# A bound at the last token on the gathers of the routed experts' rows

## What was changed

Each gather gets a bound, `NT * P - 1`: 767 in layer 0 and 511 in layer 1, the last token's row. Rows whose index lies above it are skipped without an error, and their places in the 128-row tile keep what an earlier gather (or, at first, an earlier use of the buffer) left there. The rows' indices, the scatters and all that TensorE, VectorE and ScalarE compute stay as they are.

```diff
             def gather(dst, u, done):
                 pool.sem_inc(S("pool_starts"), 1)
                 pool.indirect_dma_start(out=dst, out_offset=None, in_=f_d[l][:, :],
-                                        in_offset=bass.IndirectOffsetOnAxis(ap=idxg[:, u:u + 1], axis=0)).then_inc(done, 16)
+                                        in_offset=bass.IndirectOffsetOnAxis(ap=idxg[:, u:u + 1], axis=0),
+                                        bounds_check=NT * P - 1, oob_is_err=False).then_inc(done, 16)
```

## What the kernel has to compute

```python
gates, eidx = top 8 of 64 experts per token      # 768 tokens in layer 0, 512 in layer 1
buf  = rows of tok, sorted by expert, each expert's list padded to whole blocks
out  = (silu(buf @ w_gate[e]) * (buf @ w_up[e])) @ w_down[e]
y    = segment_sum(out * gate, token) + shared_expert(tok)
```

## Where the time went without the edit

| | before |
|---|---|
| time, median of 3 | 3294.6 us |
| time of the profiled execution | 3294.72 us |
| its span | 3292.9 us |
| PE busy | 2568.7 us (78%) |
| DVE busy | 1222.9 us (37%) |
| ACT busy | 555.6 us (17%) |
| POOL busy | 472.9 us (14%) |
| bytes moved | 702.90 MB, mean 213 GB/s |
| queue q1 (weights), share of 16 engines | 546.76 MB, 42.9% |
| queue q0 (GpSimd), share of 16 engines | 155.34 MB, 18.4% |
| chain: PE / DMA / DVE | 52% / 22% / 15% |
| of the chain, the gathers | 10% |

### One profiled run, no edit

One profiled execution on the slowest core, in us unless ns is written; L12 is line 12 of the kernel. 1 busy time (PEld: TensorE's weight loads), 2 busy tenths in 40 slices (PEclk: granted clock), 3 DMA queues, 4 the chain that ended last, 5 costly groups with the idle time before them and its releaser, 6 DMA issues.

```text
span 3292.9 us, 36879 instructions
## 1 busy us (share of the span) xinstructions
PE 2568.7 (78%) x11661; PEld 1142.1 (35%) x11662; DVE 1222.9 (37%) x3076; ACT 555.6 (17%) x908; POOL 472.9 (14%) x392
## 2 busy tenths in 40 slices
PE   7889999989999999998655730277779999966663
PEld 1444444544333333333211330264343333322221
DVE  1223332423333333333224899871242323311113
ACT  1112322211111111111111330020111111111111
POOL 0000000012122222122110049100001221211110
PEclk9999999999999999999787775688889999988786
DMA  8600001464677799999997410035074799999997
GB/s 315 210 0 0 0 0 49 189 239 86 199 258 250 242 347 316 341 305 347 361 333 303 132 34 0 17 68 153 25 289 135 258 349 311 348 369 367 363 368 262
DMA packets 167981, 702.90 MB, mean 213 GB/s; under 512 B 19062, under 2 KB 43126, under 8 KB 117498
## 3 DMA queue, kind: packets, MB, share of 16 engines
q1 hardware_dynamic: 125456, 546.76, 42.9%
q0 software_dynamic: 42464, 155.34, 18.4%
HBM read 594.99 MB, written 102.86 MB: 212 GB/s over the span
## 4 chain that ended last, share of the span: by engine, by line
PE 52%; DMA 22%; DVE 15%; issue 5%; SPq 4%; ACT 1%; DVEq 0%; POOL 0%; POOLq 0%; ACTq 0%
PE ps L692 17%; DMA sb_rows<-scratch_f,sb_idxg 10%; PE ps L677 8%; DMA sb_ring<-w_up 7%; PE ps L240 5%; PE ps L818 3%; PE ps L960 3%; PE ps L831 2%; PE ps L892 2%; PE ps L849 2%; PE ps L930 2%; PE ps L929 2%; DMA sb_ring<-scratch_acc 1%; PE ps L935 1%; SPq L442 1%
## 5 line engine op out<-in xcount | busy, mean ns | idle before, releaser
L692 PE MATMUL ps<-sb_ring,sb_work 128*64 128x512 f32 x3904 | 891.2, 610 | 169.3 <-DMA sb_ring<-w_up 164.2
L692 PEld LDWEIGHTS ps<-sb_ring,sb_work 128*64 128x64 f32 x3904 | 293.5, 141 | 747.4 <-issue 746.2
L677 PE MATMUL ps<-sb_ring,sb_work 128*64 128x512 f32 x1952 | 450.3, 603 | 4.0 <-issue 2.8
L1364 DVE TENSOR_TENSOR sb_work<-sb_work,ps 128x256 f32<-128x256 f32 x122 | 51.3, 421 | 823.6 <-ACT sb_work L1036 823.6
L1736 POOL DMA_INDIRECT sb_rows<-scratch_f,sb_idxg x126 | 123.1, 977 | 1275.3 <-DVE sb_gateg L1325 1255.6
L1741 POOL DMA_INDIRECT scratch_acc<-sb_work,sb_idxs x122 | 199.0, 1631 | 168.3 <-DVE sb_work L1351 158.1
L677 PEld LDWEIGHTS ps<-sb_ring,sb_work 128*64 128x64 f32 x1952 | 130.8, 138 | 233.0 <-issue 218.8
L1036 ACT ACTIVATE sb_work<-ps 128x256 f32<-128x256 f32 x122 | 46.7, 383 | 958.2 <-PE ps L692 958.2
L240 PE MATMUL ps<-sb_ident,sb_rows 128*128 128x128 f32 x992 | 144.7, 290 | 63.7 <-DMA sb_rows<-scratch_f,sb_idxg 63.6
L772 PE MATMUL ps<-sb_ring 128*16 128x112 f32 x64 | 14.9, 327 | 209.0 <-DVEq L1578 209.0
L1749 POOL TENSOR_TENSOR sb_work<-sb_work,sb_rows 128x256 f32<-128x256 f32 x10 | 7.6, 761 | 1085.8 <-ACT sb_rows L1002 1085.8
(11 more groups left out here) (364 smaller groups left out, 2837.8 us busy)
## 6 DMA issues: line engine op xcount, KB each, us to landing
sb_ring<-w_gate SPq DMA_DIRECT2D x128, 1024.0 KB, 9.4
sb_ring<-w_up SPq DMA_DIRECT2D x128, 1024.0 KB, 13.6
sb_ring<-w_down SPq DMA_DIRECT2D x128, 1024.0 KB, 12.8
sb_ring<-ada_w SPq DMA_DIRECT2D x12, 2048.0 KB, 9.7
sb_ring<-ada_w POOLq DMA_DIRECT2D x12, 2048.0 KB, 17.0
sb_ring<-scratch_acc SPq DMA_DIRECT2D x30, 512.0 KB, 14.7
sb_rows<-scratch_mod SPq DMA_DIRECT2D x18, 512.0 KB, 9.6
sb_ring<-w_glu SPq DMA_DIRECT2D x4, 2048.0 KB, 21.9
```

Of the source, the lines that this page charges most:

```text
L677: mm = nc.tensor.matmul(PS[h * HB:(h + 1) * HB, 4 + half, :], HHT[u][:, j, h * HB:(h + 1) * HB], dn_rhs(2 * u + h, j, half), start=j == 0, ...
L692: mm = nc.tensor.matmul(PS[h * HB:(h + 1) * HB, 2 + u, :], XT[u][:, j, h * HB:(h + 1) * HB], gu_rhs(2 * u + h, j), start=j == 0, stop=j == ...
```

## Measured

Change in run time: +0.37%.

The kernel with the bound takes 3307.3 us, the median of 13 runs, beside 3294.6 us before: ratio 1.0037, 95% interval 1.0024 to 1.0051. It is slower by 12.7 us, though it moves 24.1 MB less. The profiled execution after took 3318.14 us, 11 above its median, so its trace shows the loss larger than it is as a rule (23.4 us between the two spans). Ratios leave out the one execution that lies far apart, 5514.7 us with the weight DMAs started later; all others lie within 1% of their median.

The account below looks back on a forecast made before the run. Layer 0 was taken as nearly full on TensorE, otherwise mostly waiting for gathers; late layer 1 as DMA-limited. Regaining 25 to 30 us of waits and 16 us of DMA, about 40 of 3294.6 together, gave 3255 us, range 3215 to 3305.

Parts of the forecast that it names:

- The gather lies in every turn, and TensorE waits for it 63.6 us: Routed-expert stages: one gather in every turn of index, gather and transposes; TensorE's waits for gathered rows total 63.6 us.
- A third fewer rows, so a gather lands after 5.5 to 6.5 us instead of 7.5, and 25 to 30 us of waits come back: Gathers: 37% fewer bytes, landing in 5.5 to 6.5 us, clearing waits averaging 1.7 us; 25 to 30 of 63.6 us regained.
- A few tenths of a us for the comparison; GpSimd has room: GpSimd: a comparison per index inside the gather's 971 ns instruction adds a few tenths of a us; GpSimd has room.
- Layer 1's end is limited by weights, so 5.8 MB less give 16 us: Late layer 1, DMA engines the limit (share 0.96): 37% of 15.7 MB gathered, 5.8 MB, saves 16 us at 355 GB/s.
- The way to the other side: Gathers: index-by-index check adds about 1 us each, landing time fixed; waits grow some 30 us, to 3325 us; slower: 0.19.

## Looking back

### Why the prediction was wrong

The prediction was 3255 us with a range of 3215 to 3305 us, and faster with 0.68. Measured were 3307.3 us, 0.37% slower. The main cause: the comparison makes every gather start about 62 ns later and its instruction last 54 ns longer, and in the three units of a change of quad (when the weights of the next four experts are asked for, so that gathers run beside weight DMAs) this makes TensorE wait longer and brings its clock to the lower level more often. With all indices compared and no row skipped the kernel took 3331.4 us, 37.6 us more than before; without a bound but with the gathers started 79 ns later it took 3324.2 us, 30 us more.

- **"The gather lies in every turn, and TensorE waits for it 63.6 us": right.** But a turn (index, gather, transposes) in which the gather runs alone takes 11.96 us with and without the bound, because such a gather lands after 4.2 us and TensorE is ready for it only after 7.45. The waits belong to gathers beside weight DMAs: 52.7 of the 63.6 us to the first and second gather of the 18 changes of quad that have three such gathers, which take 8.5 to 9.8 us.
- **"A third fewer rows, so a gather lands after 5.5 to 6.5 us instead of 7.5, and 25 to 30 us of waits come back": this step failed, twice.** First, the mean of 37% is not what the critical gathers skip. An expert's first 64 tokens fill the first unit of its quad, and rows are missing in the last ones; the weight DMAs come with the change of quad, and its first two gathers, the ones that TensorE had waited for, skip about 0 and 1 of 128 rows. The gathers that run alone and skip rows land earlier (4.22 to 3.27 us), but they had time to spare. Second, beside weight DMAs a gather's time is for the most part not its bytes. The third gather of a change of quad skips about 58 of 128 rows and yet went from 7.21 to 8.29 us, and TensorE, which had never waited for it, now waited 18.3 us in all; with all its rows fetched under the same comparison it took 8.80 us. With next to no rows fetched in layer 1 the three gathers of its changes of quad still took 8.08, 7.63 and 6.92 us instead of 9.05, 8.95 and 7.33. In place of 25 to 30 us less, waits rose from 63.6 to 80.1 us.
- **"A few tenths of a us for the comparison; GpSimd has room": the size was if anything too high (62 and 54 ns), and its effect was left at next to nothing.** It is latency in the turn, not load on GpSimd. In one change of quad the first gather went from 8.7 to 9.4 us. TensorE then idled 1.91 instead of 1.14 us, and its granted clock fell to a mean of 0.76 over the next 7 us, where it had been 1.00. Between 750 and 1550 us the clock fell so 10 times, before 2 times. The down products, the same work, took 465.1 instead of 450.3 us. The Trainium skill, "TensorE: Matmul & The Clock Gate", Part 1, says that the throttled state is the default and activity releases it. The trace agrees in kind, as the clock fell behind a wait; yet an idle time of 2.74 us shortly after left the clock at 1.00, so the length of one wait does not decide it alone.
- **"Layer 1's end is limited by weights, so 5.8 MB less give 16 us": right in direction, smaller.** The last 18 units of layer 1 went from 360.9 to 351.3 us and the last 6 of layer 0 from 121.0 to 118.1 us. The first of these also fell to 355.1 us where no row was skipped, so up to 6 us of it may not be the bytes'. With the bound on layer 1 alone, the gain of these units and the loss of the others there cancelled (3294.0 us).
- **The way to the other side was named (a check of about 1 us in each gather while the landing time is fixed cost and not bytes, to 3325 us), but that cost was too high.** It took a tenth of it, 62 and 54 ns. Its second half, that the landing time is not bytes, holds for most of the time of a gather beside weight DMAs.

Why 60 ns become up to a microsecond is shown only in part. Before, the first packet of a gather comes 1.7 us after its start when it runs alone and 4.1 us in the first two gathers of a change of quad, and its packets then mix with those of the weights. In the third gather it came after 2.6 us on the mean before, and after 3.4 us with the bound (packets counted in the order of issue). SyncE issues a w_down DMA 655 ns behind this gather before and 590 ns behind it with the bound. The Trainium skill, "DMA: Bandwidth & Descriptors", Queues, rings and completion order, says that a DMA engine goes round-robin between the queues with work, a packet at a time; the trace agrees as far as both queues move at once. That relative timing is what counts is shown: with the bound kept and the weight DMAs also started some 80 ns later the kernel took 3296.6 us, and with the index ready earlier by reordering VectorE's small operations 3281.1 us (w_down then follows by 643 and 717 ns). Neither of the two was run without the bound, so how much each gives by itself is open, and so is what happens in a single DMA engine.

### What to carry to other kernels

Before counting a saving in bytes, ask which of the transfers are waited for, whether the saving falls on those, and whether their time is bytes; here half of it fell on gathers that ran alone, and beside other traffic even a gather of no rows took 7 to 8 us. An option that costs tens of nanoseconds on the issuing engine is latency in every turn, and where a transfer is issued within a microsecond of rival traffic, compare both orders and both delays, since the kernel with the bound was no longer slower once the gather started earlier. A transfer that lands just in time, as the third gathers did (7.2 us, needed after 7.45), has no wait in the profile and is the first to make one. Look at TensorE's granted clock behind every wait that grows.

### What the runs showed of the hardware

- A row skipped by the bound still makes a packet: 5,889 more packets under 512 B, at a total of 167,982 beside 167,981. Alone, a gather with all 128 rows skipped lands 2.2 us after its start, one with none 4.3 us under the same comparison.
- Beside weight DMAs a gather that fetches next to nothing still lands only after 6.92 to 8.08 us on the mean, where it took 7.33 to 9.05 us with all its rows.
- The bound costs a register move of 29 ns and takes the gather's instruction from 973 to 1027 ns, at the median.
- With no bound, a start 79 ns later cost 30 us over 122 units, three times the delays' sum.
